# One product for the right side of a chunk, and a solve spread over four tiles of TensorE

### Which function is being tuned?

```python
def step(state, inp):
    r_t, w_t, k_t, v_t, kk_t, a_t = inp
    sa = jnp.einsum('bhvk,bhk->bhv', state, -kk_t)
    state = (state * w_t[:, :, None, :]
             + sa[..., None] * (kk_t * a_t)[:, :, None, :]
             + v_t[..., None] * k_t[:, :, None, :])
    return state, jnp.einsum('bhvk,bhk->bhv', state, r_t)
```

### Which lines change?

In the upper rows of the left operand of `R`, ScalarE now writes the chunk's `kr` vectors (`krR`), and in the upper rows of `sav_of[c + 1]` VectorE writes the new state, at the end of `St`. So `R` is one product over 128 rows for every chunk, where chunks 1 to 3 had a second group of eight products over 64 rows. Only the upper rows for chunk 0 are still cleared. The solve writes each head pair to the lower or the upper half of a bank's partitions, by the pair's parity; of the two banks one is copied by VectorE and the other by ScalarE, in two copies of 64 x 128 each.

```diff
--- before.py
+++ after.py
@@ -97,17 +97,17 @@
     ("w", "aq", 1), ("gram", 0), ("scatter", 1),
     ("w", "aq", 2), ("on", "dve", "lo", 22), ("scatter", 2),
     ("w", "aq", 3), ("rot", "aq", 0), ("rot", "aq", 1), ("scatter", 3),
-    ("w", "ak", 0), ("clear", "sav"),
+    ("w", "ak", 0),
     ("w", "ak", 1), ("Y1", 0), ("Y1", 1), ("qT", 0), ("qT", 1),
     ("w", "ak", 2), ("U1", 0), ("bT", 1), ("U1", 1),
     ("w", "ak", 3), ("T1",), ("Y2",), ("rot", "ak", 0), ("rot", "ak", 1),
     ("w", "av", 0), ("U2",), ("R", 0), ("vT", 1),
     ("w", "av", 1), ("SA", 0), ("kT", 0), ("kT", 1), ("gram", 1), ("S", 0),
-    ("w", "av", 2), ("norm", 0), ("norm", 1), ("St", 0), ("Yc", 0),
+    ("w", "av", 2), ("krR", 1), ("norm", 0), ("norm", 1), ("St", 0), ("Yc", 0),
     ("w", "av", 3), ("take", "av"), ("R", 1), ("PT", 0), ("PT", 1), ("S", 1), ("norm", 2), ("norm", 3),
-    ("w", "gb", 0), ("SA", 1), ("bT", 2), ("gram", 2), ("PV", 0), ("PT", 2), ("PT", 3), ("St", 1), ("S", 2), ("Yc", 1),
+    ("w", "gb", 0), ("SA", 1), ("bT", 2), ("gram", 2), ("PV", 0), ("PT", 2), ("PT", 3), ("St", 1), ("krR", 2), ("S", 2), ("Yc", 1),
     ("w", "gb", 1), ("R", 2), ("norm", 4), ("norm", 5), ("PV", 1),
-    ("w", "gb", 2), ("SA", 2), ("PT", 4), ("PT", 5), ("gram", 3), ("S", 3), ("St", 2), ("PV", 2), ("Yc", 2), ("norm", 6), ("norm", 7),
+    ("w", "gb", 2), ("SA", 2), ("PT", 4), ("PT", 5), ("gram", 3), ("S", 3), ("krR", 3), ("St", 2), ("PV", 2), ("Yc", 2), ("norm", 6), ("norm", 7),
     ("w", "gb", 3), ("R", 3), ("take", "gb"), ("PT", 6), ("PT", 7), ("SA", 3), ("var", 0), ("rstd", 0),
     ("w", "wo", 0), ("on", "act", "hi", 38), ("PV", 3), ("Yc", 3), ("yg",), ("spread", 0),
     ("w", "wo", 1), ("on", "dve", "gn", 0, 0), ("on", "dve", "gn", 0, 1), ("on", "act", "hi", 39), ("var", 1),
@@ -156,7 +156,7 @@
                     put(("out", j // 2, j % 2) if item[1] == "wo" else (item[1], j), "proj")
             elif item == ("w", "wo", 1):
                 put(("out", 1, 2), "aux", keep=True)
-        elif item[0] not in ("take", "decay", "kk", "rk", "inv", "norm", "gn", "a_out", "gather", "t_out", "scatter", "sq", "clear", "masks", "w1", "gains", "bk1", "rkp", "rstd", "spread_in", "spread_hi", "last", "yg", "rot"):
+        elif item[0] not in ("take", "decay", "kk", "rk", "inv", "norm", "gn", "a_out", "gather", "t_out", "scatter", "sq", "clear", "masks", "w1", "gains", "bk1", "rkp", "rstd", "spread_in", "spread_hi", "last", "yg", "rot", "krR"):
             if item[0] == "spread":
                 for j in range(2):
                     put(("spread", item[1], j), "aux")
@@ -345,6 +345,8 @@
         tu_zero = sem("tu_zero")
         y_zero = sem("y_zero")
         st_done = sem("st_done")
+        st_in = sem("st_in")
+        kr_in = sem("kr_in")
         csq_done = sem("csq_done")
         v_summed = sem("v_summed")
         yc_gated = sem("yc_gated")
@@ -397,6 +399,14 @@
             for j in range(2):
                 taken(eng, "v", j)
 
+        def solved(bank, odd):
+
+            return bank[C * odd:C * odd + C, 0:2 * C].rearrange("p (a v) -> p a v", a=2)
+
+        def solved_heads(c, par, odd):
+
+            return sav_of[c][0:C, :, :].rearrange("p (a o b) v -> p a o b v", o=2, b=2)[:, :, odd, par, :]
+
         def empty(ins, job):
 
             ins.then_inc(emptied[PLACE[job][0]], 1)
@@ -534,7 +544,7 @@
             nc.gpsimd.memset(pad_a[:, :, 0:1], 0.0).then_inc(zeroed, 1)
             nc.gpsimd.memset(pad_b[:, :, 0:1], 0.0).then_inc(zeroed, 1)
             nc.gpsimd.memset(pinc[:, :, 0:1], 1.0).then_inc(zeroed, 1)
-            nc.gpsimd.memset(sav[0:C, :, :, :], 0.0).then_inc(zeroed, 1)
+            nc.gpsimd.memset(sav[0:C, 0, :, :], 0.0).then_inc(zeroed, 1)
             nc.gpsimd.memset(scan[:, :], 1.0).then_inc(ones_in, 1)
             nc.gpsimd.memset(blk[:, 1, :], 0.0).then_inc(ones_in, 1)
             pool.wait_ge(ones_in, 2)
@@ -560,10 +570,6 @@
                 elif item == ("clear", "y"):
                     taken(pool, "xT", KC // 2 - 1)
                     nc.gpsimd.memset(y_sb[:, :, :], 0.0).then_inc(y_zero, 1)
-                elif item == ("clear", "sav"):
-                    pool.wait_ge(s_t_out, 16)
-                    for c in (2, 3):
-                        nc.gpsimd.memset(sav_of[c][0:C, :, :], 0.0).then_inc(zeroed, 1)
                 elif item == ("clear", "tu"):
                     pool.wait_ge(bk_done, 2)
                     nc.gpsimd.memset(t_inv, 0.0).then_inc(tu_zero, 1)
@@ -708,6 +714,21 @@
                     act.wait_ge(ya_done, a[0] + 1)
                     taken(act, "U2")
                     A(y_hi[:, a[0], :], banks[PLACE[item][0]][:, 0:SEQ], ACT.Copy).then_inc(ya_hi, 1)
+                elif kind == "krR":
+
+                    c = a[0]
+                    for par in range(2):
+                        taken(act, "gram", 2 * c + par)
+                        dst = lr[0:C, c % 2, :, 0:C].rearrange("p (a b) n -> p a b n", b=2)[:, :, par, :]
+                        src = kr[rows_of(0, par), :, 0, :].rearrange("p (a c) n -> p a c n", c=CHUNKS)[:, :, c, :]
+                        A(dst, src, ACT.Copy).then_inc(kr_in, 1)
+                elif kind == "SA":
+                    c, job = a[0], ("SA", 2 * a[0] + 1)
+                    if c >= 2:
+                        act.wait_ge(s_t_out, 16)
+                    bank = full_bank(act, job)
+                    A(solved_heads(c, 1, 0), solved(bank, 0), ACT.Copy)
+                    empty(A(solved_heads(c, 1, 1), solved(bank, 1), ACT.Copy), job)
                 elif kind in ("Y1", "Y2"):
                     act.wait_ge(s_const, 16)
                     if kind == "Y2":
@@ -1090,13 +1111,10 @@
                     empty(ins, item)
                 elif kind == "SA":
                     c = a[0]
-                    if c >= 2:
-                        dve.wait_ge(zeroed, 5 + c - 1)
-                    for par in range(2):
-                        bank = full_bank(dve, ("SA", 2 * c + par))
-                        heads = sav_of[c][0:C, :, :].rearrange("p (a b) v -> p a b v", b=2)[:, :, par, :]
-                        empty(V.tensor_copy(heads, bank[0:C, 0:PAIRS * C].rearrange("p (a v) -> p a v", a=PAIRS)),
-                              ("SA", 2 * c + par))
+                    job = ("SA", 2 * c)
+                    bank = full_bank(dve, job)
+                    V.tensor_copy(solved_heads(c, 0, 0), solved(bank, 0))
+                    empty(V.tensor_copy(solved_heads(c, 0, 1), solved(bank, 1)), job)
                 elif kind == "St":
 
                     c = a[0]
@@ -1112,6 +1130,14 @@
                         empty(V.tensor_tensor(new, pairs_v(bank), old, ALU.add), item)
                         taken(dve, "St", c)
                         V.tensor_tensor(new, new, p_end, ALU.mult).then_inc(st_done, 1)
+                    if c < CHUNKS - 1:
+
+                        state_ready(dve, c)
+                        if c == 1:
+                            dve.wait_ge(s_t_out, 16)
+                        for par in range(2):
+                            dst = sav_of[c + 1][0:C, :, :].rearrange("p (a b) v -> p a b v", b=2)[:, :, par, :]
+                            V.tensor_copy(dst, new[rows_of(0, par)]).then_inc(st_in, 1)
                 elif kind == "yg":
 
                     last = CHUNKS - 1
@@ -1507,17 +1533,14 @@
                 taken(pe, "gram", 2 * c)
                 taken(pe, "gram", 2 * c + 1)
                 taken(pe, "vT", c // 2)
-                pe.wait_ge(zeroed, 5 if c < 2 else 5 + c - 1)
+                pe.wait_ge(zeroed, 5)
+                if c:
+                    pe.wait_ge(kr_in, 2 * c)
+                    pe.wait_ge(st_in, 2 * c)
                 for h in range(HEADS):
                     p, par = h // 2, h % 2
                     ins = mm(bank[rows_of(c, par), p * C:(p + 1) * C], lr[:, c % 2, h, 0:C], sav_of[c][:, h, :],
-                             start=(p == 0), stop=(c == 0), skip_group_check=True)
-                if c:
-                    state_ready(pe, c - 1)
-                    for h in range(HEADS):
-                        p, par = h // 2, h % 2
-                        ins = mm(bank[rows_of(c, par), p * C:(p + 1) * C], kr[rows(par), p * CHUNKS + c, 0, :],
-                                 state[rows(par), c % 2, p, :], start=False, stop=True, skip_group_check=True)
+                             start=True, stop=True)
                 fill(ins, ("R", c))
 
             def solve(c):
@@ -1526,7 +1549,7 @@
                 taken(pe, "U2")
                 for p in range(PAIRS):
                     for par in range(2):
-                        ins = mm(both[par][0:C, p * C:(p + 1) * C], u_inv[rows_of(c, par), place_of(c) * PAIRS + p, :], r_neg[rows_of(c, par), p, :],
+                        ins = mm(both[par][rows(p % 2), p // 2 * C:p // 2 * C + C], u_inv[rows_of(c, par), place_of(c) * PAIRS + p, :], r_neg[rows_of(c, par), p, :],
                                  start=True, stop=True)
```

### What does the profiler show before the change?

How to read it: one execution, slowest core, us unless ns; L and a number is a source line. 1 busy time by engine, 2 the same in 40 slices (tenths; PEclk the granted TensorE clock), 3 DMA queues, 4 the chain that set the end, 5 groups by cost and what they waited for, 6 DMA issues and landing times.

```text
span 178.8 us, 4699 instructions
## 1 busy us (share of the span) xinstructions
PE 170.7 (95%) x1900; PEld 147.9 (83%) x1900; DVE 118.0 (66%) x293; ACT 94.8 (53%) x184; POOL 90.3 (50%) x57
## 2 busy tenths in 40 slices
PE   7999999999999999999999999999999999999970
PEld 5789999899999897887877777787887987888770
DVE  0798948958523899993058977076454869875681
ACT  3796899944406770123936127563614676341352
POOL 5056259999984915007996901905055055573000
PEclk9999999999999999999999999999999999999997
DMA  5998843668369523799556540342112302620033
GB/s 199 334 317 311 257 148 120 195 208 308 74 122 323 175 102 80 190 210 286 175 182 217 178 146 2 102 137 56 67 21 104 115 12 109 246 112 0 0 117 117
DMA packets 14742, 27.61 MB, mean 154 GB/s; under 512 B 7553, under 2 KB 7937, under 8 KB 14721
## 3 DMA queue, kind: packets, MB, share of 16 engines
q1 hardware_dynamic: 14576, 27.11, 48.5%
q10 hardware_dynamic: 144, 0.20, 0.3%
HBM read 25.47 MB, written 1.84 MB: 153 GB/s over the span
## 4 chain that ended last, share of the span: by engine, by line
PE 52%; DVE 11%; DMA 11%; ACT 8%; SPq 7%; issue 5%; POOL 3%; ACTq 0%; DVEq 0%; POOLq 0%
PE bank L1193 9%; PE bank L1195 8%; PE bank L1194 8%; SPq L511 4%; DMA a_scratch<-kk 4%; PE bank L1581 3%; DMA tha<-t_scratch 3%; DMA w_raw<-in_ga 3%; POOL w_lo L546 3%; ACT w_hi L582 2%; DVE blk L857 2%; SPq L497 2%; PE bank L1417 2%; DVE blk L860 2%; PE bank L1460 1%
## 5 line engine op out<-in xcount | busy, mean ns | idle before, releaser
L546 POOL TENSOR_TENSOR w_lo<-w_raw,w_hi 128x1024 fp32r<-128x1024 f32 x34 | 82.3, 2439 | 65.4 <-ACT w_hi L582 65.4
L582 ACT ACTIVATE w_hi<-w_raw 128x1024 fp32r<-128x1024 f32 x39 | 41.2, 1062 | 29.2 <-DMA w_raw<-in_ak 13.6
L1193 PE MATMUL bank<-u_hi,w_hi 128*128 128x256 f32 x144 | 41.4, 288 | 0.0
L1194 PE MATMUL bank<-u_hi,w_lo 128*128 128x256 f32 x144 | 40.7, 283 | 0.0
L1195 PE MATMUL bank<-u_lo,w_hi 128*128 128x256 f32 x144 | 40.7, 283 | 0.0
L1193 PEld LDWEIGHTS bank<-u_hi,w_hi 128*128 128x128 f32 x144 | 27.6, 191 | 1.1 <-issue 0.5
L1194 PEld LDWEIGHTS bank<-u_hi,w_lo 128*128 128x128 f32 x144 | 27.6, 192 | 0.0
L1195 PEld LDWEIGHTS bank<-u_lo,w_hi 128*128 128x128 f32 x144 | 27.6, 192 | 0.0
L1193 PE MATMUL bank<-w_hi,u_hi 128*128 128x512 f32 x48 | 19.5, 406 | 0.0
L1195 PE MATMUL bank<-w_lo,u_hi 128*128 128x512 f32 x48 | 18.8, 391 | 0.0
L1194 PE MATMUL bank<-w_hi,u_lo 128*128 128x512 f32 x48 | 18.7, 390 | 0.0
(11 more groups left out here) (228 smaller groups left out, 306.9 us busy)
## 6 DMA issues: line engine op xcount, KB each, us to landing
w_raw<-in_wo SPq DMA_DIRECT2D x8, 512.0 KB, 3.5
w_raw<-in_k SPq DMA_DIRECT2D x4, 512.0 KB, 5.6
w_raw<-in_r SPq DMA_DIRECT2D x4, 512.0 KB, 4.9
w_raw<-in_v SPq DMA_DIRECT2D x4, 512.0 KB, 4.0
w_raw<-in_ga SPq DMA_DIRECT2D x4, 512.0 KB, 5.9
w_raw<-in_aq SPq DMA_DIRECT2D x4, 512.0 KB, 7.0
w_raw<-in_ak SPq DMA_DIRECT2D x4, 512.0 KB, 5.1
w_raw<-in_av SPq DMA_DIRECT2D x4, 512.0 KB, 5.2
```

Source lines behind the costliest of these rows:

```text
L546: nc.gpsimd.tensor_tensor(w_lo[n % SLOTS][:, :, :], w_raw[n % RAW_SLOTS][:, :, :], w_hi[n % SLOTS][:, :, :].bitcast(f32), ALU.subtract).th ...
L582: A(w_hi[n % SLOTS][:, :, :], w_raw[n % RAW_SLOTS][:, :, :], ACT.Copy).then_inc(hi_done, 1)
L1193: mm(out, a_hi, b_hi, start=first, stop=False, skip_group_check=True)
L1194: mm(out, a_lo, b_hi, start=False, stop=False, skip_group_check=True)
```

### How fast was the old version?

| what | value |
|---|---|
| median of 3 runs | 180.45 us (180.34 to 182.93) |
| the profiled execution | 180.86 us, span 178.8 us |
| TensorE matmul busy | 170.7 us, 95% of the span, 1900 instructions |
| VectorE busy | 118.0 us, 66% |
| ScalarE busy | 94.8 us, 53% |
| GpSimd busy | 90.3 us, 50% |
| share of the chain that ended last | PE 52%, DVE 11%, DMA 11%, ACT 8% |
| mean granted TensorE clock | 0.994 |

### Did it help?

The edit cost 0.69% of the run time.

The changed kernel is slower: 183.22 us median of 20 runs against 181.01 us median of 20 runs of the kernel before, a ratio of 1.0069 with a 95% interval of 1.0038 to 1.0100. The forecast was 177.6 us.

What follows compares the result with a forecast made beforehand. The prediction took TensorE to bound the chunk recurrence: 1.8 us from the right side plus 1.2 us from the solves, less 0.2 us for new waits, took 180.45 us to 177.6 us, range 176.8 to 179.2 us.

Steps and rivals of the forecast that it cites:

- two state copies of the same size should end near 112.1 us, and fit: Before chunk 1's right side: VectorE's two copies of chunk 0's new state, priced like two solve copies (0.75 us), cause no wait.
- the slack of 2.5 us: Chunk 0's new state is ready at 111.3 us and chunk 1's right side starts at 113.75 us.
- The rival on the other side: Extra copies delay VectorE and ScalarE; TensorE waits 5.0 us more over three chunks, giving 182.5 us; no separate chance given.
- TensorE bounds the stretch: Chunk recurrence, 96 to 160 us: TensorE time counts; its waits for VectorE there are only 0.4 and 0.2 us.
- the right side's 1.8 us: Chunks 1 to 3: removing eight 64-row products with the state saves 0.61 us of TensorE in each, 1.8 us in all.
- The solve's 1.2 us: Four solves using all four quarters: each falls from 0.61 to 0.3 us, giving back 1.2 us of TensorE.
- The price of 16 ns for an instruction: Taken from matrix A's products to all four quarters, 64 in about 1.0 us; the solve was expected at 16 to 19 ns.
- The 0.2 us taken off for new waits: Allowance for small new waits from the added copies, cutting the 3.0 us gain to 2.8 us.
- ScalarE has slack for more copies: ScalarE's two kr copies per chunk take about as long as VectorE's state copies, beside a weight split that has slack.

### Why was the prediction wrong?

**Main cause.** The change lets VectorE copy the new state of chunk 0 from SBUF to SBUF at the moment when GpSimd splits weights in SBUF. The two copies were held for the length of two splits: 4.79 us instead of 0.61. In the changed kernel's trace TensorE waited 2.43 us for them ahead of the right side of chunk 1, and then ran at the 1.2 GHz level for some microseconds. With GpSimd's split started only after the copies, and nothing else altered, the ratio to the kernel before went from 1.0069 (1.0038 to 1.0100) to 0.9913 (0.9870 to 0.9956). With the state read from PSUM, beside a GpSimd split that began at the same moment, the two operations took 0.84 us and the ratio was 0.9909 (0.9874 to 0.9944). So the collision costs about 1.6% of the time, some 2.8 us (1.0069 less 0.9909 to 0.9913, times 181 us), more than the change brings.

**How the loss is made up.** From the start of chunk 0's solve to the start of chunk 1's right side the changed kernel's trace needs 13.36 us (103.55 to 116.91), and with GpSimd's split started after the copies 11.00 us (102.35 to 113.35): 2.36 us for the wait. From there to the solve of chunk 1 it is 6.89 us (116.91 to 123.80) against 5.33 us (113.35 to 118.68), with the same instructions: 1.56 us for the granted clock, 0.50 to 0.56 from 117.6 to 121 us. From the solve of chunk 1 to the last spread of the group norm both need the same, 41.2 and 41.3 us. The sum of 3.9 us is for an execution above the median; the timed difference of 2.8 us is the typical one. (The spans of the two traces differ by 5.1 us; the other 1.2 us lie ahead of chunk 0's solve, see the open points.)

**The step that failed: "two state copies of the same size should end near 112.1 us, and fit".** Two errors lie in it. The price was taken from copies out of PSUM (0.75 us for two), while the new ones read SBUF. And the slack of 2.5 us was set against VectorE's own duration alone, without looking at what GpSimd did in those microseconds. The kernel before already had those splits at that place, in the timeline of GpSimd:

```profile
111.17 4.72 POOL L546 TENSOR_TENSOR w_lo<-w_raw,w_hi 128x1024 fp32r<-128x1024 f32 x2 [8.58 <-ACT w_hi L582]
```

The state there is ready at 111.26 us, 0.09 us after this pair of splits began. It also had a VectorE operation with both inputs in SBUF that is far longer than its size, beside splits of GpSimd that ran from 149.59 us on for 4.71 us:

```profile
152.88 2.23 DVE L1122 TENSOR_TENSOR yc<-yc,g_b 128x768 f32<-128x768 f32 x1
```

This is three times the columns of the 0.42 us products that read a bank, yet over five times their duration. It ended 0.81 us after the splits did (155.11 and 154.30 us), and with GpSimd idle an operation on two SBUF inputs of 1024 columns took 1.21 us (at 76.48 us).

The Trainium skill, SBUF — State Buffer, section "Who interferes with whom", says that a VectorE instruction in a 2-port mode, which a copy can enter, contends with GpSimd, and that whoever issues first keeps the shared pair of ports for its whole instruction while the other blocks fully; and that a VectorE instruction with two SBUF inputs contends with a GpSimd instruction that reads SBUF. The traces agree: the first copy ends 0.15 us after the first split (114.41 and 114.26 us), the second 0.15 us after the second (116.77 and 116.61 us, taking the pair's end). The Trainium skill, VectorE: DVE Perf Modes, section "Mode 2×_2P — use both read ports for one tensor", says that a float32 copy can use both read ports only from SBUF. The free copies agree in direction: 287 ns from SBUF and 411 ns from PSUM for 64 x 256. That the held copies were in that mode, no trace shows by itself.

**The rival on the other side was close in form, wrong in kind.** It had the extra copies delay VectorE and ScalarE in their order, with TensorE waiting 1.7 us more in each of three chunks. There was one wait, in one chunk, and it came from VectorE's copies meeting GpSimd's splits, not from the length of a queue. So its 182.5 us lies near the measured 183.2 us by luck. For chunks 2 and 3 the copies took 0.29 us each, with GpSimd idle.

**The fall of the clock was missing from the sum.** The prediction priced a new wait at its own length. In the changed kernel's trace 2.4 us of idle TensorE were followed by a stretch that took 1.6 us longer at the lower clock (6.89 against 5.33 us), and in the profile of a second execution by one that took 2.9 us longer (8.24 us). By their mean clocks not every execution has this: a fall of 3.4 us to half lowers the mean granted clock of 182 us by about 0.009. Three of the 20 timed executions of the changed kernel had a mean of 0.998 or 0.999, and took 181.5 to 182.1 us; the seven at 0.982 or below took 184.1 to 187.9 us. The ten executions with GpSimd's split started later (0.991 to 0.999) took 178.9 to 180.6 us. If those three had the wait, as both profiled executions do, the wait by itself costs about 2 us, and the clock comes on top in a part of the executions. That the wait brings the fall about is not shown: 11 of 31 executions of the kernel before also had a mean of only 0.983 to 0.987 (182.3 to 184.6 us), and its one trace has no such wait.

**TensorE bounds the stretch, and the right side's 1.8 us: held in the main.** The prediction had the chain that ended last run almost wholly over matmuls from 96 to 160 us. In the trace of the kernel before it runs over VectorE up to 104.3 us, and over TensorE only from there, but for 2.5 us at 122.3 us and 0.7 us at 137.8 us. The saving came out all the same. With the right side as one product, the old solve and no collision the ratio was 0.9884 (0.9802 to 0.9966), that is 2.1 us off 181.6. Comparing the traces, the kernel with the state read from PSUM starts its solve of chunk 1 1.16 us earlier than the kernel before, that of chunk 2 1.90 us and that of chunk 3 2.18 us earlier, so the savings of each chunk do add up on TensorE.

**The solve's 1.2 us: mis-sized and given back.** A solve took 0.39 us, not 0.3, so four saved 0.9 us. The price of 16 ns for an instruction was read from products that went to the four quarters in another order; whether the order is the reason was not tried. Alone on the kernel before, this part had a ratio of 1.0039 (0.9998 to 1.0080). As far as the traces show it, the gain ends at VectorE's work between the last chunk's output and the group norm: with the state read from PSUM TensorE starts the output of chunk 3 2.37 us ahead of the kernel before, but the last spread of the group norm only 1.72 us, and the span is 1.7 us shorter. In the trace of the solve alone TensorE waits 0.7 us there, behind a product of VectorE with two SBUF inputs that took 2.73 us beside GpSimd.

**The 0.2 us taken off for new waits: too small even without the collision.** Of 2.7 us saved (1.8 and 0.9), 1.7 us reached the span. Beside the group norm, one place gives back 0.4 us: in the changed kernel's trace TensorE is idle for 0.43 us before the products of chunk 3 at 140.13 us, and ScalarE's copies that free a bank of the second solve end at 140.03 us, behind a weight split that began at 138.54 us. That these copies are what it waits for is inferred.

**ScalarE has slack for more copies: partly.** Its six state copies, put there in place of VectorE's, took 0.42 us each and avoided the collision, yet the ratio was 1.0013 (0.9967 to 1.0059), where the two kernels that kept them on VectorE without the collision had 0.991. So the added work in ScalarE's order costs about 1%, about as much as the merged right side brings; the trace places 0.7 us of it, between the solves of chunks 2 and 3.

**Open.** In both traces of the changed kernel TensorE stands idle for 1.1 and 1.8 us in the middle of a group of small products ahead of the first right side, at "issue", waiting for nothing that the profile shows. In the second of them the clock was also down behind it (0.50 from 102 to 105 us), which is a loss apart from the collision; in the first it was not (1.00 from 95 to 100 us). The four kernels with the one-product right side that avoid the collision, or copy by ScalarE, have 0 to 0.4 us there. Both profiled executions took more than the median (184.19 and 187.68 us), so this may be a matter of those executions. How much of the timed difference it makes is not settled.

### What carries over to other kernels?

Before a copy is added to VectorE, look in the same microseconds of the trace at GpSimd: if VectorE copies from SBUF, or reads both inputs there, and GpSimd works in SBUF, the slack has to hold GpSimd's remaining operations, not the copy. Reading from PSUM, or one wait that puts GpSimd behind, turns 1.007 into 0.991 here. And behind a new wait of TensorE of this length look at the granted clock: in both traces here a slower stretch followed.

### What did the runs show of the hardware?

- Two VectorE copies of 64 x 256 floats, 0.29 us each alone, took 2.44 and 2.33 us beside two GpSimd operations of 2.4 us, each copy about as long as one operation: the second split started at 114.21 us, ahead of the second copy at 114.44 us.
- A VectorE operation that reads PSUM and writes SBUF beside the same GpSimd operation took its usual 0.42 us, and so did ScalarE's copy from SBUF to SBUF.
- A VectorE reduction within SBUF was not held either: in the kernel before it took 0.30 us for 144 columns beside a split (at 62.91 us) and 0.33 us for 169 columns with GpSimd idle (at 63.75 us).
- In one trace the granted clock fell to 0.50 not during the 2.4 us in which TensorE stood idle but less than 1 us after it was busy again (1.00 up to 117.5 us, 0.50 from 118 us), and stayed there until about 121 us; in the other long execution the fall came within the idle stretch (0.91 for it) and lasted until after 125 us.
